# Sums with ones in a hybrid decoder layer: split float32r products in place of float32 ones, with a slot of their own for the split

**Trace summary.** One profiled execution on the slowest core, in us unless ns is written; L12 is line 12 of the kernel. 1 busy time (PEld: TensorE's weight loads), 2 busy tenths in 40 slices (PEclk: granted clock), 3 DMA queues, 4 the chain that ended last, 5 costly groups with the idle time before them and its releaser, 6 DMA issues.

```text
span 2551.4 us, 33131 instructions
## 1 busy us (share of the span) xinstructions
PE 2524.8 (99%) x11643; PEld 2096.1 (82%) x11643; DVE 1364.5 (53%) x1493; ACT 1232.1 (48%) x1494; POOL 104.5 (4%) x156
## 2 busy tenths in 40 slices
PE   8999999999999999999999999999999999999998
PEld 7888888888888888888888888888788888888886
DVE  5445454554455457666676464465554544444444
ACT  5444444454445456757575444454544444443442
POOL 4000000000011001101010000000100000000000
PEclk9999999999999999999999999999999999999999
DMA  7666666666667655455454666765666666667654
GB/s 245 189 189 188 190 188 190 190 195 194 193 216 259 195 176 143 149 148 150 138 157 131 207 184 196 229 200 194 192 183 195 191 186 191 185 193 240 191 194 144
DMA packets 286020, 478.89 MB, mean 188 GB/s; under 512 B 17388, under 2 KB 91248, under 8 KB 285168
## 3 DMA queue, kind: packets, MB, share of 16 engines
q1 hardware_dynamic: 279648, 455.16, 59.6%
q0 software_dynamic: 5200, 20.50, 2.3%
q10 hardware_dynamic: 1088, 2.10, 0.3%
HBM read 469.30 MB, written 8.39 MB: 187 GB/s over the span
## 4 chain that ended last, share of the span: by engine, by line
PE 97%; ACT 1%; DMA 1%; DVE 1%; issue 0%; POOL 0%; POOLq 0%; DVEq 0%; ACTq 0%
PE acc L505 91%; PE mix L524 1%; DMA post_a<-n_ffn_post 1%; PE mix L751 1%; PE mix L728 0%; PE mix L718 0%; PE mix L675 0%; DVE nat L1351 0%; PE mix L708 0%; PE mix L609 0%; PE mix L720 0%; PE mix L644 0%; DMA nat<-x 0%; ACT whi L889 0%; PE mix L689 0%
## 5 line engine op out<-in xcount | busy, mean ns | idle before, releaser
L1296 DVE TENSOR_TENSOR wlo<-raw,whi 128x1024 fp32r<-128x1024 f32 x860 | 1054.1, 1228 | 906.1 <-ACT whi L889 902.2
L889 ACT ACTIVATE whi<-raw 128x1024 fp32r<-128x1024 f32 x860 | 910.2, 1060 | 1226.9 <-PE acc L505 1204.2
L505 PE MATMUL acc<-whi,x_hi 128*128 128x512 f32 x1664 | 651.4, 391 | 0.2 <-DVE wlo L1692 0.2
L505 PE MATMUL acc<-whi,x_lo 128*128 128x512 f32 x1664 | 648.4, 390 | 0.0
L505 PE MATMUL acc<-wlo,x_hi 128*128 128x512 f32 x1664 | 648.2, 390 | 0.0
L505 PEld LDWEIGHTS acc<-whi,x_lo 128*128 128x128 f32 x1664 | 312.8, 188 | 65.4
L505 PEld LDWEIGHTS acc<-whi,x_hi 128*128 128x128 f32 x1664 | 313.0, 188 | 64.4 <-issue 0.5
L505 PEld LDWEIGHTS acc<-wlo,x_hi 128*128 128x128 f32 x1664 | 313.0, 188 | 63.9
L505 PE MATMUL acc<-whi,u_hi 128*128 128x512 f32 x896 | 360.2, 402 | 0.0
L505 PE MATMUL acc<-whi,u_lo 128*128 128x512 f32 x896 | 349.6, 390 | 0.0
L505 PE MATMUL acc<-wlo,u_hi 128*128 128x512 f32 x896 | 349.3, 390 | 0.0
(11 more groups left out here) (309 smaller groups left out, 1391.4 us busy)
## 6 DMA issues: line engine op xcount, KB each, us to landing
raw<-w_ffn_gu SPq DMA_DIRECT2D x352, 512.0 KB
raw<-w_ffn_down SPq DMA_DIRECT2D x176, 512.0 KB
raw<-w_in SPq DMA_DIRECT2D x224, 256.0 KB
raw<-w_in SPq DMA_DIRECT2D x96, 512.0 KB
raw<-w_mem_kv SPq DMA_DIRECT2D x32, 512.0 KB
raw<-w_out SPq DMA_DIRECT2D x32, 512.0 KB
raw<-w_in SPq DMA_DIRECT2D x64, 128.0 KB
raw<-w_up_gla SPq DMA_DIRECT2D x16, 512.0 KB
```

Source lines behind the costliest of these rows:

```text
L505: ins = nc.tensor.matmul(acc[:, par, t, :], x[:, k0 + k, cols], w[:, s, k, :], start=first and k == 0 and m == 0, stop=last and k == UK - ...
L889: act(whi[:, s], raw[:, s], ACT.Copy).then_inc(hi_ready, 1)
L1296: tt(wlo[:, s], raw[:, s], whi[:, s].bitcast(fp32), ALU.subtract).then_inc(lo_ready, 1)
```

**Old kernel.**

| what | value |
|---|---|
| time, median of 3 runs | 2553.8 us (2552.81 to 2554.4) |
| the profiled execution's own time | 2553.03 us |
| its span | 2551.4 us |
| granted TensorE clock | 0.997 |
| TensorE products busy | 2524.8 us, 99% |
| VectorE busy | 1364.5 us, 53% |
| ScalarE busy | 1232.1 us, 48% |
| GpSimd busy | 104.5 us, 4% |
| chain that ended last, share of TensorE | 97% |
| 1056 to 1174 us (one group), TensorE busy | 117.83 us of 118.00 |
| the same, VectorE and ScalarE | 79.19 and 75.22 us |
| decay operand on GpSimd, one | 1035 ns |

**Reference program.**

```python
# u = rmsnorm(h); P = u @ W_in, split among the head groups
qkv = causal_short_conv(gdn_qkv, gdn_conv)          # 4 taps, then silu
q, k, v = split(qkv)
q = q * rsqrt(sum(q * q) + EPS) * 128 ** -0.5       # per head: sums of squares over 128
k = k * rsqrt(sum(k * k) + EPS)
beta = sigmoid(gdn_b)
g = -exp(gdn_a_log) * softplus(gdn_a + gdn_dt_bias) # log decay per token and head
gcum = cumsum(g)                                    # along the tokens of a chunk
decay = where(causal, exp(gcum_i - gcum_j), 0)
# ... chunked delta rule with q, k, v, beta, gcum, decay; beside it 4 heads of gated
# linear attention and 4 of cross-attention; then gates, W_out, and two SwiGLU blocks
```

**Modification.** The two kinds of sums with ones are done as float32r products of a rounded part and of what the rounding left, added in the accumulator. The parts of the log decay are made once, on VectorE, and GpSimd builds the operand of each group from both. The squares are rounded by ScalarE (a copy) and the rest is subtracted by VectorE, in a slot added ahead of the sums; step 4 and all later ones come one slot later, and the empty slot behind the last step is gone. The new tiles lie over old ones, small semaphores that are used once are merged into three, and `lrT` and `lr2g` move into a shared region.

```diff
-STEP_AT = ([0, 1, None, 2, 3, 4, 5, None] + list(range(6, 26)) + [None, 26, None] + 32 * [None])
+SPLIT_SUMS = 27
+STEP_AT = ([0, 1, None, 2, 3, SPLIT_SUMS, 4, 5, None] + list(range(6, 26)) + [None, 26] + 32 * [None])
...
+            [("zbh", U4, f32r), ("zbl", U4, f32r), ("gap", [P, 8, P], fp32), ("sqh", [P, 8, P], f32r)],
+            [("sql", [P, 8, P], f32r)],
...
-        ones = sb("ones", [P, P])
+        onesr = sb("onesr", [P, P], f32r)
+        ones = onesr[:, :].bitcast(fp32)
+        ghr = sb("ghr", [P, NT, GDN_H], f32r)
...
-        st = sb("st", [P, 5, NT, GDN_H])
+        st = sb("st", [P, 7, NT, GDN_H])
...
 (GpSimd)
-                pl.tensor_tensor(zb[:, :, :].rearrange("p (h t) n -> p h t n", t=NT),
-                                 tri[:, :].unsqueeze(1).unsqueeze(1).broadcast_to([P, 2, NT, P]),
-                                 gs[:, 0:NT, :].rearrange("p t h -> p h t").unsqueeze(3).broadcast_to([P, 2, NT, P]),
-                                 ALU.mult).then_inc(sem("grhs_ready"), 1)
+                for dst, o in ((zbh, 10), (zbl, 12)):
+                    ins = pl.tensor_tensor(dst[:, :, :].rearrange("p (h t) n -> p h t n", t=NT),
+                                           tri[:, :].unsqueeze(1).unsqueeze(1).broadcast_to([P, 2, NT, P]),
+                                           gs[:, o:o + NT, :].rearrange("p t h -> p h t").unsqueeze(3).broadcast_to([P, 2, NT, P]),
+                                           ALU.mult)
+                ins.then_inc(sem("grhs_ready"), 1)
...
 (TensorE, steps 1 and 4)
-                    nc.tensor.matmul(mix[:, 3, :], ones[:, :], zb[:, :, :].rearrange("p u n -> p (u n)"),
-                                     start=True, stop=True).then_inc(sem("gsums_done"), 1)
+                    nc.tensor.matmul(mix[:, 3, :], onesr[:, :], zbh[:, :, :].rearrange("p u n -> p (u n)"), start=True, stop=False)
+                    nc.tensor.matmul(mix[:, 3, :], onesr[:, :], zbl[:, :, :].rearrange("p u n -> p (u n)"),
+                                     start=False, stop=True).then_inc(sem("gsums_done"), 1)
...
-                    need("sq_ready")
+                    need("sq_split")
                     for b in range(2):
-                        nc.tensor.matmul(mix[:, b, :], ones[:, :], sq[:, 4 * b:4 * b + 4, :].rearrange("p u n -> p (u n)"),
-                                         start=True, stop=True)
+                        for part, s in enumerate((sqh, sql)):
+                            nc.tensor.matmul(mix[:, b, :], onesr[:, :], s[:, 4 * b:4 * b + 4, :].rearrange("p u n -> p (u n)"),
+                                             start=part == 0, stop=part == 1)
...
 (ScalarE, step 3)
                     need("conv_silu", g * 3 + 3)
+                    need("gsums_done")
                     act(sq[:, :, :], conv[:, 0:4, :].rearrange("p a (b n) -> p (a b) n", n=P), ACT.Square).then_inc(sem("sq_ready"), 1)
+                    need("sq_ready")
+                    act(sqh[:, :, :], sq[:, :, :], ACT.Copy).then_inc(sem("sq_hi"), 1)
...
 (VectorE, once for all groups)
+                    nc.vector.tensor_copy(ghr[:, :, :], st[:, 0]).then_inc(once("g_hi")[0], 1)
+                    ve.wait_ge(*once("g_hi"))
+                    nc.vector.tensor_copy(st[:, 5], ghr[:, :, :].bitcast(fp32))
+                    tt(st[:, 6], st[:, 0], ghr[:, :, :].bitcast(fp32), ALU.subtract).then_inc(once("g_lo")[0], 1)
...
 (VectorE, the new slot)
+                if j == SPLIT_SUMS:
+
+                    need("sq_hi")
+                    tt(sql[:, :, :], sq[:, :, :], sqh[:, :, :].bitcast(fp32), ALU.subtract).then_inc(sem("sq_split"), 1)
```

More of the change, by code:

```diff
@@ L75 @@
 SPLIT_SMALL = 20
+ONCE = {"act_once": ("wsm_hi", "small_T_ready", "small_out", "tanh_b", "lrT_ready", "softplus", "exp_g", "exp_rest"),
+        "pe_once": ("small_done", "small_rows", "lrT_done", "gsum_done"),
+        "dve_once": ("wsm_lo", "beta", "a_bias", "softplus_sum", "logdecay", "g_hi", "g_lo", "g_out", "g_rest", "neg_beta")}
 LOG_SCALE = -0.5 * math.log(GDN_D)
@@ L114, in sem, with once @@
             return sems[name]
+        def once(name):
+            for of, names in ONCE.items():
+                if name in names:
+                    return sem(of), names.index(name) + 1
         raw = sb("raw", [P, RING, UK, CW])
@@ L128, in hybrid_layer @@
             [("below_post", [P, 80, SEQ], fp32), ("post_a", [P, 2, CW], fp32)],
+            [("below_lr", [P, 80, SEQ], fp32), ("lrT", [RANK, SEQ], fp32), ("lr2g", [RANK, P], fp32)],
             [("res_mix", [P, NT, D], fp32), ("post_mix", [P, D], fp32)],
@@ L134, in hybrid_layer @@
         small_T, vec, convn, post_a = ov["small_T"], ov["vec"], ov["convn"], ov["post_a"]
-        res_mix, post_mix = ov["res_mix"], ov["post_mix"]
+        res_mix, post_mix, lrT, lr2g = ov["res_mix"], ov["post_mix"], ov["lrT"], ov["lr2g"]
         U4 = [P, 4, P]
@@ L144, in hybrid_layer @@
              ("mkh", [P, 2, SEQ], fp32), ("mvh", [P, 2, 256], fp32)],
+            [("zbh", U4, f32r), ("zbl", U4, f32r), ("gap", [P, 8, P], fp32), ("sqh", [P, 8, P], f32r)],
+            [("sql", [P, 8, P], f32r)],
             [("res_ffn2", [P, NT, D], fp32), ("post_ffn2", [P, D], fp32)])
+        zbh, zbl, sqh, sql = (ov[k] for k in ("zbh", "zbl", "sqh", "sql"))
         x_hi, x_lo = ov["x_hi"], ov["x_lo"]
@@ L192, in hybrid_layer @@
         dnorm = sb("dnorm", [P, GDN_D])
-        lr2g = sb("lr2g", [RANK, P])
-        lrT = sb("lrT", [RANK, SEQ])
         small = sb("small", [P, NT, 32])
@@ L197, in hybrid_layer @@
         dtb = sb("dtb", [P, GDN_H])
-        st = sb("st", [P, 5, NT, GDN_H])
+        st = sb("st", [P, 7, NT, GDN_H])
         stw = sb("stw", [P, 4, NT, GDN_H])
-        gs = sb("gs", [P, 10, 2])
+        gs = sb("gs", [P, 14, 2])
         cwg = sb("cwg", [P, TAPS * 3, 2])
@@ L605, in small_steps @@
                 if j == 0:
-                    pe.wait_ge(sem("wsm_lo"), 1)
+                    pe.wait_ge(*once("wsm_lo"))
                     for k in range(KT_D):
@@ L610, in small_steps @@
                                                    start=k == 0 and m == 0, stop=k == KT_D - 1 and m == 2)
-                    ins.then_inc(sem("small_done"), 1)
+                    ins.then_inc(once("small_done")[0], 1)
                 if j == 1:
-                    pe.wait_ge(sem("small_T_ready"), 1)
+                    pe.wait_ge(*once("small_T_ready"))
                     for t in range(NT):
                         ins = nc.tensor.transpose(mix[:, 1, t * 32:(t + 1) * 32], small_T[:, t * P:(t + 1) * P], ident[0:32, 0:32])
-                    ins.then_inc(sem("small_rows"), 1)
+                    ins.then_inc(once("small_rows")[0], 1)
                 if j == 3:
-                    pe.wait_ge(sem("small_out"), 1)
+                    pe.wait_ge(*once("small_out"))
                     for t in range(NT):
                         ins = nc.tensor.transpose(mix[0:RANK, 1, t * P:(t + 1) * P], small[:, t, 0:RANK], ident)
-                    ins.then_inc(sem("lrT_done"), 1)
+                    ins.then_inc(once("lrT_done")[0], 1)
                 if j == 7:
-                    pe.wait_ge(sem("logdecay"), 1)
+                    pe.wait_ge(*once("logdecay"))
                     av = st[:, 0].rearrange("p t h -> p (t h)")
                     nc.tensor.matmul(mix[:, 2, 0:16], tri[:, :], av, start=True, stop=True)
-                    nc.tensor.matmul(mix[:, 2, 16:32], ones[:, :], av, start=True, stop=True).then_inc(sem("gsum_done"), 1)
+                    nc.tensor.matmul(mix[:, 2, 16:32], ones[:, :], av, start=True, stop=True).then_inc(once("gsum_done")[0], 1)
             def mixer_steps(slot, g):
@@ L1011, in tasks @@
                         ac.wait_ge(sem("wsm_in"), 2 * 16)
-                        act(wsmh[:, :, :], wsm[:, :, :], ACT.Copy).then_inc(sem("wsm_hi"), 1)
+                        act(wsmh[:, :, :], wsm[:, :, :], ACT.Copy).then_inc(once("wsm_hi")[0], 1)
                     if j % U_D == U_D - 1:
@@ L1038, in small_steps @@
                 if j == 0:
-                    ac.wait_ge(sem("small_done"), 1)
-                    act(small_T[:, :], mix[0:32, 0, 0:SEQ], ACT.Copy).then_inc(sem("small_T_ready"), 1)
+                    ac.wait_ge(*once("small_done"))
+                    act(small_T[:, :], mix[0:32, 0, 0:SEQ], ACT.Copy).then_inc(once("small_T_ready")[0], 1)
                 if j == 2:
                     ac.wait_ge(sem("norm_rs"), R_H1 + 1)
-                    ac.wait_ge(sem("small_rows"), 1)
+                    ac.wait_ge(*once("small_rows"))
                     for t in range(NT):
                         ins = act(small[:, t, :], mix[:, 1, t * 32:(t + 1) * 32], ACT.Copy, scale=rs[:, R_H1, t:t + 1])
-                    ins.then_inc(sem("small_out"), 1)
-                    ac.wait_ge(sem("small_out"), 1)
-                    act(stw[:, 0], small[:, :, RANK:RANK + GDN_H], ACT.Tanh, scale=0.5).then_inc(sem("tanh_b"), 1)
```

(49 more changed lines are left out.)

**After the run.** The edit hardly moved the run time (-0.26%).

| | before | after |
|---|---|---|
| median of 11 runs of each | 2552.8 us | 2546.5 us (2545.59 to 2547.9) |
| ratio, 95% interval | | 0.9974 [0.9967, 0.9982] |
| span of the profiled execution | 2551.4 us | 2543.9 us |
| TensorE products busy | 2524.8 us | 2517.9 us |
| VectorE / ScalarE / GpSimd busy | 1364.5 / 1232.1 / 104.5 us | 1370.6 / 1235.4 / 108.6 us |

The change makes the kernel 6.3 us faster. The eleven runs of the kernel before, which include the three that were known ahead, have a median 1.0 us under the median of those three.

A forecast was written before the change was run, and what follows sets the result against it. The prediction took TensorE to bound the stretch where the change acts. From 2553.8 us it took off 6.0 us for shorter sums and added 0.6 us for waiting, giving 2548.4 us, range 2546.8 to 2551.5 us.

The forecast's parts named there:

- TensorE bounds the stretch: In the mixer groups: TensorE is busy for all but 0.2 us of each, so its stream's gains or losses count.
- The decay sum goes from 0.86 to 0.46 us: Decay sum with ones in each group: two float32r products replace one float32 product on TensorE, 0.40 us less.
- GpSimd's second product: Decay operand of each group: the added GpSimd product, about 1.0 us, ends well before the decay sum at 1058.49.
- The squares go from 2.02 to 0.92 us: Sums of squares in each group: four float32r products take 0.92 us, so 1.10 us less if nothing waits.
- The new chain: Ahead of the squares' sums: subtraction ends near 957.65, TensorE wants it near 957.8; 0.1 to 0.2 us waiting a group.
- the term of 0.6 us: All groups together: TensorE's waiting for the rest of the squares, 0.1 to 0.2 us in each, added to the time.
- only the last step's distance changes: Later steps of a group keep their distances; the last does not, but still has two slots to the next group.
- the sum of 6.0 us: TensorE's saving on decay sums and squares: together 1.5 us in each of four groups, 6.0 us.
- The way to slower: Split of the weights comes late: TensorE loses 2.75 us, one slot, a group; 2559 us; chance of slower 0.04.

**Why the prediction was right in its mechanism and wrong in its size.**

The measured outcome is 6.3 us less (ratio 0.9974 [0.9967, 0.9982]), and its main cause is that TensorE, busy without a gap in the four mixer groups, spends less time on the sums with ones, as two float32r products hold it for less time than the one float32 product that they replace. By the traces the four groups took 6.2 us less. Taken one at a time, the parts of the change gave this in the same stretch: the decay sums alone 1.8 us; the added slot alone, with all sums still float32, 1.4 us, mostly the wait for the squares that it removes; the squares with that slot 4.5 us, so 3.1 us for their shorter products. Shorter products are thus 4.9 of 6.4 us, and with everything in place 0.2 us is lost again, nearly all of it to an operand of GpSimd that comes late. The decay and the slot alone are too small for the whole runs to show (ratios 0.9997 and 0.9996, both intervals include 1); the squares with their slot gave 0.9981 [0.9972, 0.9991] in whole runs.

Point by point:

- **TensorE bounds the stretch.** Right. In the kernel before it was busy for 117.83 of 118.00 us of a group, and what was taken from its stream came off the time.
- **The decay sum goes from 0.86 to 0.46 us.** Right: with it alone changed, the two float32r products held TensorE for 0.45 us, and a group gave back 0.43 to 0.48 us where 0.40 us were forecast. In the whole change three of the four groups came to 0.48 to 0.52 us, for the reason given below at GpSimd's second product. A float32 product of 512 columns has a distance of about 0.43 us for each of its two records, a float32r product 0.23 us. The Trainium skill says in "FP8 and Floating Point Precision", section "TensorE Precision Notes", that a true float32 product takes four passes through the array; the trace agrees, since 0.86 us is nearly four times the 0.23 us of one float32r product.
- **The squares go from 2.02 to 0.92 us.** Right: 0.93 us after. With the slot alone the float32 sums took 1.71 us, so 0.31 us of the 2.02 us was the wait for ScalarE's squares and what starting again costs, and 1.71 us was product time.
- **The new chain (squares, rounded copy, subtraction) has almost no slack, which costs 0.1 to 0.2 us a group, 0.6 us in all.** This is the step that failed. The chain was placed right: the rest was forecast to be ready near 957.65, with TensorE coming near 957.8, and it was ready 0.14 to 0.23 us ahead of TensorE (955.81 against 956.04 in the first group of the trace after). But no product of TensorE waited for it; in the last group the load of the weights did, for 0.17 us, and the sums there took 0.94 us against 0.91 to 0.93 us in the others. So the term of 0.6 us measured 0.03 us at most. I had put a price on a slack that my own sum had as positive. Without that term the sum says 6.0 us.
- **GpSimd's second product ends well before TensorE wants it.** Wrong in three of the four groups, though it cost little. It ended 0.10 to 0.13 us ahead of the sum product, and the load of that product's weights, which else starts with the product ahead, had waited 0.18 to 0.21 us for it; the two products then held TensorE for 0.48 to 0.52 us instead of 0.45 us, 0.16 us in all. That only the last step's distance changes was forecast rightly, but what follows from it was not: GpSimd starts a group behind that last step, now one slot nearer, and its lead fell from 1.9 us (decay sums alone, old distances) to 0.1 us. The wait that was forecast at the squares came, much smaller, at this operand.
- **The time.** 2548.4 us was 5.4 us off the 2553.8 us of three runs; 6.3 us was measured, with 2552.8 us for the kernel before. The change of 5.4 us lies within the measured interval of 4.6 to 8.4 us, but the time lies 0.3 us under the low end of the range, 2546.8 us. Three things add up to the 1.9 us by which the time was missed: 0.6 us for a wait that hardly came, 0.3 us by which the gain was larger than the sum of 6.0 us, and 1.0 us of the starting value itself, for which the range, with 1.6 us below the forecast, left too little.
- **The way to slower, in which the copy and the subtraction push the split of the weights so late that TensorE loses 2.75 us a group.** It did not happen: TensorE waited for no weights in the groups. Another way to slower opens without the slot. With the subtraction in the same step as the sums, TensorE waited 2.4 us in each group for the rest of the squares and the kernel took 2561.43 us, 8.6 us more than before. This says what the added slot is worth: about 15 us against having the split without it.

**What to carry to other kernels.**

Where one engine runs without a gap, price a change by the distances from start to start on that engine, read where nothing waits, and then test each new operand against the instant at which that engine wants it; in this case an operand that was ready as the last product ahead started, 0.2 us early, cost nothing, and one that came 0.1 us ahead of its product cost 0.03 to 0.07 us, as the load of the weights had waited for it. When an operand needs one more engine pass, give it a slot of its own. When steps move, look also at what an idle engine does behind the last of them, as GpSimd here, for its lead may be what shrinks. Of the forecast of a gain of some tenths of a per cent, the starting value's own uncertainty is a large part, and the range has to carry it.

**What the runs showed of the hardware.**

A wait of TensorE of only 2.4 us in a stretch that is otherwise full could cost more than itself: with the split in the same slot as its sums, three of four such waits were followed by a few us with a granted clock near half (0.53 over 3.4 us behind the first wait, 0.58 over 3.5 us behind the second, 0.66 over 3.5 us behind the third; the level is 1.2 of 2.4 GHz), in which weight products started 0.43 us apart instead of 0.23 us. These groups lost 2.5 to 2.8 us against the kernel before, the fourth, with the same wait and a granted clock of 1.00, lost 1.1 us. The clock cost 1.4 to 1.6 us on top of 2.4 us; why the fourth was spared stays open. The Trainium skill describes, in "TensorE: Matmul & The Clock Gate", section "What's actually happening", a gate whose default state is the slow one and which activity opens; the falls here, each behind a wait, agree with that, and the full clock behind the fourth wait shows that a wait of this length need not bring one.

A short wait also costs a little beyond itself without any fall of the clock. In the kernel before, the squares' sums of the first group started 0.20 us later than they could have, and the stretch to the product behind them was 0.31 us longer than with the slot. And an operand that only the load of the weights waited for (0.21 us), with its product still on time, made the next product start 0.29 us behind it instead of 0.23.
